# Head norm of the RWKV outputs: by feature with two square products, in place of token rows that are normed and turned back

**Profile.** One profiled execution on the slowest core, in us unless ns is written; L12 is line 12 of the kernel. 1 busy time (PEld: TensorE's weight loads), 2 busy tenths in 40 slices (PEclk: granted clock), 3 DMA queues, 4 the chain that ended last, 5 costly groups with the idle time before them and its releaser, 6 DMA issues.

```text
span 1466.9 us, 29342 instructions
## 1 busy us (share of the span) xinstructions
PE 1426.2 (97%) x11325; PEld 1275.9 (87%) x11326; DVE 1172.7 (80%) x1580; ACT 951.1 (65%) x1257; POOL 75.9 (5%) x152
## 2 busy tenths in 40 slices
PE   8999989999999999999999999999999999999997
PEld 8989978999999899888788888888888888888884
DVE  5686578555535899867998998899988999898997
ACT  4464455433333796476778887778777887877873
POOL 8300000000000000000000000000000000000000
PEclk9999999999999999999999999999999999999999
DMA  9521004545445352227999999999999999999992
GB/s 271 160 90 35 2 17 152 164 146 157 151 130 166 96 178 89 87 59 286 338 392 396 404 395 397 351 397 375 373 398 351 405 379 368 398 344 411 391 350 88
DMA packets 162214, 371.62 MB, mean 253 GB/s; under 512 B 10232, under 2 KB 85968, under 8 KB 162128
## 3 DMA queue, kind: packets, MB, share of 16 engines
q1 hardware_dynamic: 159352, 361.18, 67.3%
q0 software_dynamic: 2160, 7.87, 2.0%
q10 hardware_dynamic: 616, 1.37, 0.2%
HBM read 360.68 MB, written 9.71 MB: 252 GB/s over the span
## 4 chain that ended last, share of the span: by engine, by line
PE 87%; DVE 8%; ACT 3%; issue 1%; ACTq 0%; DVEq 0%
PE psum L1373 10%; PE psum L1374 10%; PE psum L1375 10%; PE psum L596 10%; PE psum L598 9%; PE psum L597 9%; PE psum L1397 5%; PE psum L1399 5%; PE psum L1398 5%; PE psum L712 2%; DVE w_lo L2186 1%; PE psum L1382 1%; PE psum L1135 1%; DVE wd_lo L1470 1%; PE psum L696 1%
## 5 line engine op out<-in xcount | busy, mean ns | idle before, releaser
L2186 DVE TENSOR_TENSOR w_lo<-moe_ring,w_hi 128x1024 fp32r<-128x1024 f32 (+1 forms) x560 | 609.1, 1162 | 29.3 <-ACT w_hi L2918 29.1
L2918 ACT ACTIVATE w_hi<-moe_ring 128x1024 fp32r<-128x1024 f32 (+1 forms) x560 | 531.7, 1014 | 72.5 <-PE psum L1399 38.6
L1373 PE MATMUL psum<-w_hi,xe_hi 128*128 128x512 f32 (+1 forms) x768 | 288.1, 375 | 1.8 <-DVE w_lo L2186 1.4
L1374 PE MATMUL psum<-w_hi,xe_lo 128*128 128x512 f32 (+1 forms) x768 | 285.9, 372 | 0.0
L1375 PE MATMUL psum<-w_lo,xe_hi 128*128 128x512 f32 (+1 forms) x768 | 285.4, 372 | 0.0
L1470 DVE TENSOR_TENSOR wd_lo<-arena,wd_hi 128x1024 fp32r<-128x1024 f32 x141 | 170.0, 1209 | 133.0 <-ACT wd_hi L2443 132.7
L596 PE MATMUL psum<-in_hi,wd_hi 128*128 128x320 f32 x800 | 250.6, 313 | 1.8 <-DVE wd_lo L1470 1.2
L2443 ACT ACTIVATE wd_hi<-arena 128x1024 fp32r<-128x1024 f32 (+1 forms) x140 | 146.2, 1047 | 157.1 <-PE psum L598 151.8
L598 PE MATMUL psum<-in_hi,wd_lo 128*128 128x320 f32 x800 | 247.2, 309 | 0.0
L597 PE MATMUL psum<-in_lo,wd_hi 128*128 128x320 f32 x800 | 247.1, 309 | 0.0
L1373 PEld LDWEIGHTS psum<-w_hi,xe_hi 128*128 128x128 f32 x768 | 144.5, 188 | 28.7 <-DVE w_lo L2186 2.7
(11 more groups left out here) (449 smaller groups left out, 1795.0 us busy)
## 6 DMA issues: line engine op xcount, KB each, us to landing
moe_ring<-in_moe_w SPq DMA_DIRECT2D x216, 1024.0 KB, 8.7
moe_ring<-in_moe_w SPq DMA_DIRECT2D x64, 768.0 KB, 5.7
arena<-in_ffn_w SPq DMA_DIRECT2D x30, 1024.0 KB, 5.3
arena<-in_w_in_c SPq DMA_DIRECT2D x16, 1024.0 KB, 5.5
arena<-in_w_in_ab SPq DMA_DIRECT2D x12, 1024.0 KB, 5.4
arena<-in_w_out_ab SPq DMA_DIRECT2D x4, 1024.0 KB, 5.2
arena<-in_w_out_c SPq DMA_DIRECT2D x4, 1024.0 KB, 5.0
arena<-in_ffn_w SPq DMA_DIRECT2D x4, 768.0 KB, 4.3
```

The lines of the kernel that those rows point to most:

```text
L1373: pe.matmul(b[:, 0:w], xe_hi[:, k, :], hi_[:, c0:c1], start=(k == 0), stop=False)
L1374: pe.matmul(b[:, 0:w], xe_lo[:, k, :], hi_[:, c0:c1], start=False, stop=False)
L2186: dve.tensor_tensor(w_lo[:, i % UNITS, 0:unit_words(i)], moe_unit(i), w_hi[:, i % UNITS, 0:unit_words(i)], ALU.subtract)\
L2918: act.activation(w_hi[:, i % UNITS, 0:unit_words(i)], moe_unit(i), ACT.Copy).then_inc(S("e_hi"), 1)
```

**Timings so far.**

| what | value |
|---|---|
| median of three runs | 1469.05 us (1467.27 to 1469.33) |
| the profiled execution's own time | 1468.75 us |
| its span in the profile | 1466.9 us |
| PE / DVE / ACT busy over the span | 97% / 80% / 65% |
| 180 to 190 us: PE, DVE, ACT busy | 7.36, 6.08, 2.14 us of 10 |
| 190 to 200 us: PE, DVE, ACT busy | 7.85, 8.57, 6.15 us of 10 |
| 200 to 210 us: PE, DVE, ACT busy | 8.57, 9.70, 6.34 us of 10 |
| 210 to 220 us: PE, DVE, ACT busy | 10.00, 7.27, 6.68 us of 10 |

**Computes.**

```
o, s_rwkv = rwkv7_recurrence(r, w, k, v, kk, a, s_rwkv)          # 8 heads of 64 features
mu_o  = jnp.mean(o, -1, keepdims=True)
var_o = jnp.mean(jnp.square(o - mu_o), -1, keepdims=True)
o = ((o - mu_o) * lax.rsqrt(var_o + RWKV_GN_EPS)).reshape(...) * p['rwkv_gn_w'][j] + p['rwkv_gn_b'][j]
o_rwkv = (o + bonus) * g
o_g, s_gla = chunk_gated_linear_attention(...)
o_g = rms_norm(o_g, p['gla_norm_w'][j]) * jax.nn.silu(og)
out = jnp.concatenate([o_rwkv, o_g], axis=-1) @ p['w_out_ab'][j]
```

**Patch.** The output products of a chunk step swap their operands, so that outputs come with features on the partitions, in one bank. For each step TensorE then multiplies the kept outputs by a centring matrix (identity minus a block mean), ScalarE squares that, TensorE sums the squares over a head with a block of ones, and ScalarE takes Ln and Exp of whole values (256 or 512 columns) in place of one figure for each row. VectorE multiplies centred values by the deviation's inverse, by the gate, and adds a bonus that was gated during the inverse's last levels. The gate takes the weight on ScalarE in the first step. `rows_back` goes, `in_hi` waits for all four steps, and a GLA output product writes 128 values at once where two products wrote 64 each.

```diff
-                bo = take_pair(("o", i), "o_done", i + 1, o_at)
-                turned_pairs(bo, step, lambda c, f: G1[:, c, f, 1, :], values, 0, 1, True, False)
-                turned_pairs(bo, step, inputs(1), carried, 0, 1, False, False)
+                bo = take(("o", i), "o_done", i + 1, o_at)
+                each(bo, step, values, lambda c, f: G1[:, c, f, 1, :], True, False)
+                each(bo, step, carried, inputs(1), False, False)
+                if i:
+                    outputs_centred(i - 1)
...
                     gla_keys(w1_at)
+                if i:
+                    outputs_squared(i - 1)
                 pe.wait_ge(*at_count("u_done", i + 1))
...
             gla_updates()
-            pe.wait_ge(*at_count("gn_done", 1))
...
-            rows_back([c for c in PLACE if PLACE[c] < 3], True)
...
+            outputs_centred(len(STEPS) - 1)
...
-            gla_outputs(0, go, [0, 1, 2])
-            pe.wait_ge(*at_count("gn_done", 2))
-            rows_back([c for c in PLACE if PLACE[c] >= 3], False)
-            gla_outputs(0, go, [3])
+            gla_outputs(0, go, [0, 1])
+            outputs_squared(len(STEPS) - 1)
+            gla_outputs(0, go, [2, 3])
```

On VectorE the scaled outputs of a step come after the next step's state, the gated ones within the step after that; those of the last step come after all four GLA states. ScalarE's order around the end of the steps:

```diff
             for i, step in enumerate(STEPS):
+                if i:
+                    norm_squares(i - 1)
                 act.wait_ge(*at_count("seq_full", 4 * i + 2))
...
+            norm_std(len(STEPS) - 2)
             act.wait_ge(*at_count("gla_ds_full", 1))
             act.activation(gla_s[:, 0].rearrange("p f n -> p (f n)"), where["gla_ds", 0][:, 0:2 * GDV], ACT.Copy).then_inc(S("gla_s"), 1)
+            norm_squares(len(STEPS) - 1)
+            norm_std(len(STEPS) - 1)
             half_rounded(2 * OUT_T + 1)
-            norm_squares(NEARLY, NCH, 1)
-            norm_std(NEARLY, NCH, 1)
             half_rounded(2 * (OUT_T + 1))
```

More of the change, by code:

```diff
@@ L93, in mixed_trunk @@
         ident2 = sb("ident2", [P, C])
+        centring = sb("centring", [P, P])
         ident4 = sb("ident4", [P, NL])
@@ L218, in mixed_trunk @@
         At = heads5(oT_all[:, 0:NCH * CW])
-        Osq = At
         m2 = Region(0, RPC * (T + 2))
@@ L226, in mixed_trunk, with by_chunk @@
         W1s, U = Tm, Xm
+        def by_chunk(ap, step):
+            return ap[:, 0:RF, :].rearrange("p f (c t) -> p c f t", t=C)[:, step[0]:step[-1] + 1:max(1, step[-1] - step[0])]
         Osb = heads5(arena[:, RPC * (T + 2):RPC * (T + 2) + NCH * CW])
@@ L342, in mixed_trunk @@
         gz_s = sb("gz_s", [P, T])
-        stat = sb("stat", [P, 2, NCH * RF])
         mean = sb("mean", [P, T])
@@ L799, in gla_outputs, with row_halves @@
             def gla_outputs(j, two, those):
[L801 to L810, removed]
+                def row_halves(left, right, col, start, stop):
+                    for par in range(2):
+                        rows = slice(64 * par, 64 * par + 64)
+                        mm = pe.matmul(two[par][:, col:col + C], left(rows), right(rows), start=start, stop=stop,
+                                       skip_group_check=True)
+                        if stop:
+                            mm.then_inc(S("gla_o_full"), 1)
                 for i, c in enumerate(GLA_CHUNKS[j]):
@@ L819, in gla_outputs @@
                         if c:
-                            quarters(lambda r_: gla_s[r_, STATE_OF[c], f, :], lambda r_: gla["Z"][r_, f, chunk(c)],
+                            row_halves(lambda r_: gla_s[r_, STATE_OF[c], f, :], lambda r_: gla["Z"][r_, f, chunk(c)],
                                      (2 * i + f) * C, first, False)
-                        quarters(lambda r_: gla_tv[r_, c, f, :], lambda r_: gla_sc[r_, c, f, :], (2 * i + f) * C,
+                        row_halves(lambda r_: gla_tv[r_, c, f, :], lambda r_: gla_sc[r_, c, f, :], (2 * i + f) * C,
                                  first and c == 0, final)
@@ L947, in inputs, with after_w1, kept_outputs @@
                 return of_chunk
-            dh_at, score_at, w1_at, u_at, o_at = 1, 0, (2, 3), (4, 5), (6, 7)
+            dh_at, score_at, var_at, w1_at, u_at, o_at, centred_at = 1, 0, 0, (2, 3), (4, 5), 6, 7
             turn[0] += (dh_at - turn[0]) % 8
             values = lambda c, f: TV[:, c, f, :]
+            def after_w1(c, f):
+                return U[:, PLACE[c], f, :]
+            def kept_outputs(i):
+                place, n = PLACE[STEPS[i][0]], len(STEPS[i])
+                return Osb[:, place:place + n].rearrange("p c f n -> p (c f n)")
+            def outputs_centred(i):
+                pe.wait_ge(*at_count("o_done", i + 1))
+                if i == 0:
+                    pe.wait_ge(*at_count("centring", 1))
+                b = take(("centred", i), "gn_scaled", i + 1, centred_at)
[6 more added lines that the diff above has]
+                pe.matmul(b[:, 0:x.shape[-1]], bdones[:, :], x, start=True, stop=True).then_inc(S("gn_full"), 1)
             for i, step in enumerate(STEPS):
@@ L977, in _ @@
                     gla_keys(w1_at)
+                if i:
+                    outputs_squared(i - 1)
                 pe.wait_ge(*at_count("u_done", i + 1))
-                each(dh, step, lambda c, f: TQ[:, c, f, :], lambda c, f: U[:, PLACE[c], f, :], False, True).then_inc(S("seq_full"), 1)
-                turned_pairs(bo, step, lambda c, f: G2[:, c, f, :], lambda c, f: U[:, PLACE[c], f, :], 0, 1, False, True)\
-                    .then_inc(S("seq_full"), 1)
+                each(dh, step, lambda c, f: TQ[:, c, f, :], after_w1, False, True).then_inc(S("seq_full"), 1)
@@ L982, in _ @@
+                each(bo, step, after_w1, lambda c, f: G2[:, c, f, :], False, True).then_inc(S("seq_full"), 1)
             gla_updates()
-            pe.wait_ge(*at_count("gn_done", 1))
[L984 to L996, removed]
@@ L998, in _ @@
-            rows_back([c for c in PLACE if PLACE[c] < 3], True)
-            go = [take(("gla_o", par, 0), "gla_o", par + 1) for par in range(2)]
+            outputs_centred(len(STEPS) - 1)
+            turn[0] += 4
+            go = [take(("gla_o", par, 0), "gla_o", par + 1, u_at[par]) for par in range(2)]
             pe.wait_ge(*at_count("gla_sc", LEVELS + 2))
             pe.wait_ge(*at_count("gla_state_in", 16))
-            gla_outputs(0, go, [0, 1, 2])
-            pe.wait_ge(*at_count("gn_done", 2))
@@ L1004, in _ @@
-            rows_back([c for c in PLACE if PLACE[c] >= 3], False)
-            gla_outputs(0, go, [3])
+            gla_outputs(0, go, [0, 1])
+            outputs_squared(len(STEPS) - 1)
+            gla_outputs(0, go, [2, 3])
             go = [take(("gla_o", par, 1), "gla_o", par + 3) for par in range(2)]
             gla_outputs(1, go, [4])
+            turn[0] += 2
             def early_sum(n_):
@@ L1583, in _ @@
             dve.wait_ge(*at_count("masks", 3))
+            dve.scalar_tensor_tensor(centring[:, :], bdones[:, :], -1.0 / RN, ident[:, :], ALU.mult, ALU.add).then_inc(S("centring"), 1)
             def log_sigmoid(a, x, out):
@@ L1735, in _ @@
                 gla_step(lv + 1)
[L1737 to L1758, removed]
-                dve.wait_ge(*at_count("gn_std", i + 1))
-                dve.tensor_tensor(o3, o3, bc(stat[:, 1, RF * a0_:RF * a1_], 2, RN), ALU.mult).then_inc(S("gn_done"), 1)
@@ L1762, in _ @@
-            NEARLY = PLACE[STEPS[1][-1]] + 1
+                if lv >= LAST - 1:
+                    half = slice(2 * (lv + 1 - LAST), 2 * (lv + 1 - LAST) + 2)
+                    dve.wait_ge(*at_count("lora_done", 3 * RF))
+                    dve.tensor_tensor(BV[:, half, :], BV[:, half, :], GT[:, half, :], ALU.mult).then_inc(S("bias_gated"), 1)
+            def outputs_scaled(i):
+                step = STEPS[i]
+                n, place = len(step), PLACE[step[0]]
+                dve.wait_ge(*at_count("gn_std", i + 1))
+                x = Osb[:, place:place + n].rearrange("p c f n -> p (c f n)")
+                dve.tensor_tensor(x, where["centred", i][:, 0:n * CW], x, ALU.mult).then_inc(S("gn_scaled"), 1)
@@ L1763, in _ @@
+            def outputs_gated(i):
+                step = STEPS[i]
+                n, place = len(step), PLACE[step[0]]
+                x = Osb[:, place:place + n]
+                dve.wait_ge(*at_count("gn_scaled", i + 1))
+                dve.wait_ge(*at_count("gate_scaled", RF))
+                link(dve.tensor_tensor(x, x, by_chunk(GT, step), ALU.mult))
+                dve.tensor_tensor(by_chunk(oT, step), x, by_chunk(BV, step), ALU.add).then_inc(S("rwkv_out"), 1)
             for i, step in enumerate(STEPS):
@@ L1772, in _ @@
                     chain_operands(gla)
[L1773 to L1777, removed]
+                else:
+                    outputs_gated(i - 2)
                 dve.wait_ge(*at_count("seq_full", 4 * i + 3))
@@ L1789, in _ @@
                 dve.wait_ge(*at_count("h_done", i + 1))
[L1790 to L1796, removed]
+                if i:
+                    outputs_scaled(i - 1)
+            outputs_gated(len(STEPS) - 2)
```

(44 more changed lines are left out.)

**Forecast.** Between 175 and 207 us a chain through TensorE, VectorE and ScalarE was to bound the kernel: first rounding 2.5 us later, 2 us from the steps included, less 0.8 us won, about 1.7 us later; 1470.5 us, range 1466 to 1474.5 us.

**Effect.** About level: a run takes 0.42% more time than it did.

The changed kernel takes 1476.37 us (median of five runs, 1474.57 to 1476.84) against 1469.05 us before; the ratio is 1.0042, interval 1.0031 to 1.0053. It is slower by 4.6 to 7.8 us. The profiled execution spans 1475.0 us where that of before spans 1466.9 us, and the difference of 8.1 us is complete when the GLA head sums begin, at 215.36 us in place of 207.27 us.

What follows compares the result with a forecast made beforehand.

Steps and rivals of the forecast that it cites:

- Net about 2 us lost: Chunk steps: extra products cost about 1.4 us in the second, 0.6 us in each later step; about 0.5 us comes back.
- ScalarE's order: Tail: weight tiles, 1.05 us each, and GLA copies, 1.08 us, stand before the first rounding, put near 204.1 us.
- The gain in the projection: Projection start: four blocks' rounding no longer waits for VectorE; about 5.6 us becomes 4.8 us, 0.8 us won.
- If the extra products and ScalarE's order add up without the gain: Strongest way to slower, steps and tail: some 4.5 us lost, 1473.5 us; slower was given 0.27.
- What is won or lost up to 207 us stays: Behind the changed stretch: from 210 us TensorE is busy 10.00 of 10 us, so earlier differences remain.

**Why the prediction was wrong.**

The forecast was 1470.5 us, no change that counts, with 1466 to 1474.5 us; 1476.37 us was measured, 7.3 us over before.

Three stretches are spoken of here: the chunk steps, from the second step's first product to the first GLA update; the tail, from there to the first product of the output projection; and the projection's first half, from there to the first product of the GLA head sums. The norm products are the change's centring and squares' products.

**The main cause** is the chunk steps, which grew from 12.83 to 17.90 us, by 5.07 us. Six norm products on the whole array, two of 512 and four of 256 columns, were put between products of TensorE where the only waits were 0.28, 0.28 and 0.39 us, one in each step, for VectorE's copy. That is shown in two ways: put alone into the kernel before, with nothing else of the change, such products made the steps 3.63 us longer and the kernel 1473.53 us against 1470.13 us; issued twice in the changed kernel they made the steps 3.44 us longer again. The other 1.44 us of the steps' 5.07 us are put down to the output products, which now use two tiles and one bank: 0.92 us for 32 instructions in place of about 0.47 us. Alone in the kernel before (two tiles, but two banks) the two-tile form cost 0.19 us, since it fell into waits for VectorE's copy; together with the norm products it finds no wait left. That is argued from the sum, no run has the two together and nothing else. The sum is 4.62 us of norm products, plus 3 x 0.45 us of outputs, less 0.95 us of waits that were filled, 5.02 us; 5.07 us was measured, and a single step is up to 0.17 us off.

**The step that failed first: "Net about 2 us lost" in the steps.** The sum behind it was 2.1 us, and 5.07 us was measured. That the products lie on the chain was foreseen; three terms were mis-sized or missing. First, a product was priced by its columns, 0.43 us for 256 and 0.86 us for 512; it covers 0.63 and 1.05 us of the chain, 0.2 us more each, 1.2 us in all. The price came from the head sums, eight instructions in one row in one tiling mode; in the steps each norm product stands among 64x64 tiles. Issued as two 64x64 tiles with the same columns, the norm products made the steps 2.02 us shorter. Second, a wait of TensorE of 0.28 us in each step was to hide part of the centring product. It was there to be filled, but the output products had become slower by about 0.45 us in each step, 1.35 us in all, and the forecast had no term for that. Third, 0.5 us was to come back from VectorE's sums, which leave the last steps. Before the change TensorE waits 0.39 us for the copy in the last step where the third step has 0.28 us, and 1.03 us behind it where the third step has 0.75 us, so these sums held it by 0.4 us at most; the 0.11 us at the copy is in the 0.95 us of filled waits, and the sum above closes without a further gain. The three make 1.2 + 1.35 + 0.5 = 3.05 us, and the steps were 2.97 us longer than forecast.

**The tail: ScalarE's order was right, the sum too small.** The forecast put the first rounding 2.5 us later than before, 0.5 us of it beyond the steps. It came 6.6 us later, and the tail itself grew by 1.55 us. The two weight tiles (1.99 us) and the GLA copies (1.06 us) do stand ahead of it, as said; the weight tile that had been rounded earlier is 0.95 us of the chain. Not foreseen was that halving the count of the GLA output products makes them slower: 72 instructions of 128 values take 4.5 us where 144 of 64 values took 2.7 us. 24 of them delay the last squares' product, by 0.63 us on the chain. With ScalarE's order and the GLA products both put back the tail was 7.89 us and the kernel 1471.17 us.

**The gain in the projection was right.** 0.8 us was forecast; its first half took 4.14 us in place of 5.01 us, 0.87 us won, when the clock was 1.00. In the first profile the clock was 0.50 there and the half took 6.48 us. The lower clock was in no term of the forecast. In a second profile it stayed up there, fell at two later places, and the kernel took 1476.27 us all the same.

**"If the extra products and ScalarE's order add up without the gain", 1473.5 us,** was the way to slower that was named. The direction was right and the prices too small; the gain in the projection, which it left out, did come.

**What is won or lost up to 207 us stays,** the forecast said. The distance of every changed kernel to the kernel before is the same, within 0.2 us, from 220 to 630 us. Behind that it changes by up to 3.3 us.

What stays open: without the clock's fall the three stretches account for 5.75 us, less 0.5 us won ahead of them; the two sets of runs give 7.3 and 6.1 us. Two things behind 207 us come and go in the profiles. First, somewhere between 631 and 643 us TensorE pauses for 1.9 to 2.4 us in seven of the eight profiles, released by nothing that the profile shows; with the tail put back TensorE waits 0.17 us at that line, and that kernel wins 1.2 us there. Why is not shown. Second, the clock fell to 0.50 at 208 us in the first profile of the changed kernel (2.34 us lost), at 639.5 and 701 us in the second (about 2.9 us lost), while the falls near 685 us in the profiles of the kernel before and of the one with the tail put back move nothing behind them. Putting the tail back gave 5.2 us: 1.58 us of tail, 1.2 us of the pause, and the remaining 2.4 us is about what the clock cost in either profile of the changed kernel. This is read from one or two profiles each. Whether the tail of the changed kernel brings the falls about was not tested; if it does, the tail costs as much of the 7.3 us as the steps do. How much of the tail's 1.58 us belongs to the GLA products and how much to ScalarE's order was read from the chain, 0.63 and 0.95 us, and not run apart.

**What to carry to other kernels.**

Moving a sum from VectorE to TensorE because "no engine is full" is mostly paid for where TensorE's order is the chain (3.63 us of 4.62 us here): look at whether the instruction behind the place starts without a gap, and price the product with its neighbours, not from a row of its own kind. One idle wait hides one newcomer: if two parts of a change count on the same wait, the second pays. A matrix that is zero off its diagonal blocks can go through the array in the tiles that its neighbours use (2.02 us less in the steps here), and half as many instructions are no gain if each takes more than twice as long: 72 GLA products of 128 values took 4.5 us, 144 of 64 values 2.7 us. Two profiles can also differ by 3 us far behind the change, as here near 640 and 700 us: follow their distance to the end, not only where the change is.

**What the runs showed of the hardware.**

Two rows of one list each, first the kernel after, then the one with the tail put back (groups by form: engine, operation, shapes, count, busy us, mean ns, idle before):

```profile
L809 PE MATMUL psum<-arena 64*128 64x64 f32 x72 | 4.5, 275 | 0.0
L809 PEld LDWEIGHTS psum<-arena 64*128 64x128 f32 x72 | 4.2, 188 | 0.7 <-DVE arena L1816 0.3 <-issue 0.3
...
L970 PEld LDWEIGHTS psum<-arena,centring 128*128 128x128 f32 x2 | 0.3, 188 | 0.2 <-issue 0.2
```

```profile
L811 PE MATMUL psum<-arena 64*64 64x64 f32 x144 | 2.7, 222 | 0.0
...
L811 PEld LDWEIGHTS psum<-arena 64*64 64x64 f32 x144 | 2.4, 134 | 0.7 <-issue 0.7
```

A float32 weight load of 64x128 takes 188 ns, as one of 128x128; one of 64x64 takes 134 ns. More of the small ones run side by side: 72 x 188 ns stand in 4.2 us of busy time, about 3 at once, and 144 x 134 ns in 2.4 us, about 8 at once. The products follow: 4.5 us for 72 against 2.7 us for 144. The Trainium skill, "TensorE: Matmul & The Clock Gate", section LDWEIGHTS (loading the stationary operand), says that the time goes by the columns and not by the rows, and the two loads of 188 ns agree; half the columns take less time, but not half of it.

The granted clock fell to 0.50 after a pause of 1.50 us of TensorE in one profile of the changed kernel and not after the same pause in another. In that other one it fell after pauses of 2.39 us (at 639.5 us) and 1.82 us (at 701 us), and the first kept 1.00 after pauses of 2.12 and 1.81 us at the same two places. Where the clock falls in a single profile is therefore weak evidence for a kernel.
